# First products of the next stage's projection moved behind the MLP and the first layer's tail, borders reordered, block barriers dropped

### What is the reference?

```python
def mixer_output(u, v, h_b, o, w_s, b_s, ln_v_g, ln_v_b, hn_g, w_out):
    y_a = spatial_gating(u, v, w_s, b_s, ln_v_g, ln_v_b)
    y_b = head_norm(h_b, hn_g).astype(o.dtype) * jax.nn.sigmoid(o)
    return jnp.concatenate([y_a, y_b], axis=-1) @ w_out
def channel_mlp(h, w1, b1, w2, b2):
    return jnp.square(jax.nn.relu(h @ w1 + b1)) @ w2 + b2
def second_block(x, p, norm_g, w_in, ...):
    for i in range(DEPTH_2):                      # 2 layers
        h = rms_norm(x, norm_g[i])
        z = h @ w_in[i]
        z_a, z_b, z_c = split_cols(z, (RWKV_IN_WIDTH, DSA_IN_WIDTH, DIL_IN_WIDTH))
        y_a = rwkv7_branch(z_a, ...)
        y_b = dsa_branch(z_b, ...)
        y_c = dilated_branch(z_c, ...)
        x = x + jnp.concatenate([y_a, y_b, y_c], axis=-1) @ w_out[i]
        gate = jax.nn.sigmoid(rms_norm(x, ple_norm_g[i]) @ ple_w_gate[i])
        x = x + gate * (p[i] @ ple_w_proj[i])
    return rms_norm(x, final_norm_g)
```

### Which lines change?

1. No barrier ahead of a block but the first; semaphores are freed one block later.
2. The last tiles of projection `o`: all eight (before: six) are made in the recurrence's block, the last two kept in PSUM and squashed from there. The gating statistics, norms and gains of the first two tiles move from `mid` into the end of the recurrence's block; in `mid` those of later tiles are placed earlier, and the norm is made in place.
3. `mlp`: two of four sums of token operands move from the end of `mid` into `mlp`, and each up round starts with the two products that need no sum. The gain and offset of the second norm move from GpSimd to VectorE.
4. PSUM banks of `mlp` and `tail` are kept through to `win2`. Five tiles of the first chunk of `win2` (two for the second layer, behind the first layer's tail) are made ahead in them: in `mlp` four before the transposes of tile 6 and one between those of tiles 6 and 7.
5. The end of `dsa_attend` and the squares of the keys at the end of `win2` are placed in another order, and two steps of the recurrence `rwkv` start later.

```diff
     def block(self):
-
-        self.nc.all_engine_barrier()
+        Phase.blocks += 1
+        if Phase.blocks == 1:
+            self.nc.all_engine_barrier()
         return self.nc.Block()
...
-LATE_FROM = 2
+LATE_FROM = 0
...
+def mid_groups(act, M, n):
+    j = n % 2
+    act.wait_ge(M["var0"], START + n + 1)
+    act.activation(M["sd"][:, j, :], M["sd"][:, j, :], ACT.Sqrt).then_inc(M["sd0"], 1)
+    yield
+    sd, nb, v = M["sd"], M["nb"], M["uv"][n % 3][:, 1, :]
+    act.wait_ge(M["nb0"], START + n + 1)
+    act.activation(v, v, ACT.Identity, scale=sd[:, j, 4:5], bias=nb[:, j, 4:5]).then_inc(M["vn_scaled"], 1)
+    for q in range(4):
+        h = M["H"][:, MID_ORDER[n], 0, q * P:(q + 1) * P]
+        ins = act.activation(h, h, ACT.Identity, scale=sd[:, j, q:q + 1], bias=nb[:, j, q:q + 1])
+    ins.then_inc(M["hs_scaled"], 1)
+    yield
...
-    LATE = MID_ORDER[LATE_FROM:]
-    OPEN, EACH = 6, 2
+    LATE = MID_ORDER[2:] + MID_ORDER[:2]
+    OPEN, EACH = 8, 2
     TAKE_AFTER = {1: 1, 3: 2, 5: 3, 7: 4}
+    STORED = NT - 2
...
+                dve.wait_ge(M["const_in"], START + N_MID_CONST * DMA)
+                mid_statistics(dve, s, M, 0)
+                mid_statistics(dve, s, M, 1)
+                for n in range(2):
+                    mid_slopes(dve, s, M, n)
+                    mid_gains(dve, s, M, n)
...
+                def squash(n):
+                    k = STORED + n
+                    act.wait_ge(late_made, START + k + 1)
+                    act.activation(M["o"][:, n, :], acc[:, k % 2, :], ACT.Sigmoid).then_inc(M["sigmoid"], 1)
...
-                    if i == NT - 1:
-                        mid_squash(act, M, 0)
-                        mid_squash(act, M, 1)
                     if i in TAKE_AFTER:
                         take(TAKE_AFTER[i])
                 second(NT - 1)
-                take(len(LATE) - 1)
+                take(STORED - 1)
+                normed = [mid_groups(act, M, n) for n in range(2)]
+                for _ in range(2):
+                    for n in range(2):
+                        next(normed[n])
+                squash(0)
+                squash(1)
...
-            statistics(0)
-            slopes(0)
-            gains(0)
-            statistics(1)
-            slopes(1)
             rows_out(0)
-            gains(1)
             take(1, 0)
...
@@ -1314,16 +1370,16 @@
                     take(2, p - 2)
                 if p + 2 < NT:
                     statistics(p + 2)
+                if p + 2 < NT:
+                    slopes(p + 2)
                 if 0 <= p - 1 < DONE:
                     second(p - 1)
                 if p + 2 < NT:
-                    slopes(p + 2)
+                    gains(p + 2)
                 if 0 <= p - 1 < DONE:
                     slope(p - 1, 1, sd2r, nbr2)
                 if p == NT - 1:
                     token_sums()
-                if p + 2 < NT:
-                    gains(p + 2)
                 if p + 1 < NT:
                     take(1, p + 1)
...
+def hold_banks(nc, Z, name):
+
+    Z["held"] = ExitStack()
+    Z["bk"] = Z["held"].enter_context(nc.psum_tensor(name, [P, 8, COL], F32))
+    return Z["bk"]
+
...
-                gp.wait_ge(const_in, START + N_CONST * DMA)
-                for n in range(NT):
-                    gp.wait_ge(centered, START + n + 1)
-                    gp.tensor_tensor(t[n % 2][:, :], t[n % 2][:, :], rows[:, 2, :], ALU.mult).then_inc(b_ready, 1)
-                    gp.wait_ge(b_ready, START + n + 1)
-                    gp.tensor_tensor(t[n % 2][:, :], t[n % 2][:, :], rows[:, 3, :], ALU.add).then_inc(x2_ready, 1)
...
+                def gains(n):
+                    j = n % 2
+                    dve.wait_ge(centered, START + n + 1)
+                    dve.tensor_tensor(t[j][:, :], t[j][:, :], rows[:, 2, :], ALU.mult).then_inc(b_ready, 1)
+                    yield
+                    dve.wait_ge(b_ready, START + n + 1)
+                    dve.tensor_tensor(t[j][:, :], t[j][:, :], rows[:, 3, :], ALU.add).then_inc(x2_ready, 1)
+                    yield
...
                 weight_sums(0)
+                b12, b21, b22 = hT[:, LO, tok(0, 1)], hT[:, HI, tok(0, 0)], hT[:, HI, tok(0, 1)]
+                dve.tensor_tensor(b12, b22, b12, ALU.subtract)
+                dve.tensor_tensor(tsums[:, 2, :, :], b21, tsums[:, 1, :, :], ALU.subtract).then_inc(first_tsums, 1)
...
+                    product(b15[:, c1], a11, b11)
+                    product(b26[:, c1], a12, b21)
                     pe.wait_ge(summed, START + 2 * n + 1)
-                    product(b26[:, c2], s2, t2)
-                    product(b15[:, c2], s1, t1)
-                    product(b15[:, c1], a11, b11).then_inc(part, 1)
-                    product(b26[:, c1], a12, b21).then_inc(part, 1)
+                    product(b15[:, c2], s1, t1).then_inc(part, 1)
+                    product(b26[:, c2], s2, t2).then_inc(part, 1)
+                    if n == 0:
+                        pe.wait_ge(first_tsums, START + 1)
                     product(b74[:, c1], a21, b12)
...
+                def win_tile(u):
+                    if u == 0:
+                        pe.wait_ge(taken_a, START + 2 * WIN_AHEAD[0])
+                        pe.wait_ge(Z["win_w"][0], START + DMA)
+                    if u in (0, 2):
+                        pe.wait_ge(pair_copied, START + 7 + u // 2)
+                    else:
+                        pe.wait_ge(pair_summed, START + {1: 22, 3: 24, 4: 23}[u])
+                    for k in range(KC):
+                        mm = pe.matmul(bk[:, u if u < 3 else u + 1, 0:win_cols], hT[:, k, u * P:(u + 1) * P], win_wt[:, k, 0:win_cols], start=k == 0, stop=k == KC - 1)
+                    if u == WIN_AHEAD[0] - 1:
+                        mm.then_inc(win_made, 1)
+
...
-                for n in (6, 7):
-                    turn(n, 0, TURN)
-                    turn(n, 1, B5)
+                for u in range(4):
+                    win_tile(u)
+                turn(6, 0, TURN)
+                turn(6, 1, B3)
+                win_tile(4)
+                turn(7, 0, TURN)
+                turn(7, 1, B3)
+                pe.wait_ge(win_made, START + 1)
...
+                    yield
+                    yield
                     if ahead:
                         yield from scaled(n + 1)
...
-                DVE_AT = {2: 1, 3: 1, 4: 1, 5: 2, 6: 1, 7: 1}
+                DVE_AT = {2: 1, 5: 2}
...
+                    for _ in range(DVE_AT.get(m - LATE, 0)):
+                        next(opening)
                     if h == 1 and i >= 2:
                         rows_out(i - 2)
-                    for _ in range(DVE_AT.get(m - LATE, 0)):
-                        next(opening)
+                for _ in range(4):
+                    next(opening)
+                rows_out(NT - 2)
                 for _ in opening:
                     pass
-                rows_out(NT - 2)
                 rows_out(NT - 1)
...
-                        if u - 1 in ends_tile:
+                        before = u - 1 in ends_tile and p < NM // 2 - 2
+                        if before:
                             take_rows(ends_tile[u - 1])
                         for m in islice(ahead, 2 // len(of_pair[p])):
                             exps(m)
-                            if LATE <= m - 2 < LATE + 5:
+                            if m - LATE in (2, 3, 5):
                                 next(opening)
+                        if u - 1 in ends_tile and not before:
+                            take_rows(ends_tile[u - 1])
+                        if p == NM // 2 - 2:
+                            next(opening)
                     if p < len(KEPT):
                         take_kept(p)
+                next(opening)
                 take_rows(NT - 1)
...
+            def win_tile(u):
+                k = turn_index(3, u)
+                pe.wait_ge(Z["win_w"][l + 1], START + DMA)
+                pe.wait_ge(projected, START + 2 * NT)
+                pe.wait_ge(taken_a, START + k + 1)
+                pe.wait_ge(taken_v, START + k + 1)
+                for q in range(KC):
+                    mm = pe.matmul(wp[:, u, 0:win_cols], hT[:, q, u * P:(u + 1) * P], win_wt[:, q, 0:win_cols], start=q == 0, stop=q == KC - 1)
+                if u == WIN_AHEAD[l + 1] - 1:
+                    mm.then_inc(win_made, 1)
+
...
+                if p == NT + 1 and not last:
+                    for u in range(WIN_AHEAD[l + 1]):
+                        win_tile(u)
                 if two and not last:
...
+            if not last:
+                pe.wait_ge(win_made, START + 1)
...
+WIN_AHEAD = (5, 2)
...
+        bk = Z["bk"]
+        acc, tp, pair = bk[:, 0:RING, :], bk[:, RING, :].rearrange("p (k t) -> p k t", t=P), bk[:, RING + 1:8, :]
...
+                    if u < AHEAD:
+                        if q0 > 0:
+                            pe.sem_inc(made, 1)
+                        return
                     if q0 == 0:
```

(85 more changed lines are left out.)

113 lines of the change are left out of this document (66 added, 47 removed).

### What did one profiled run look like?

How to read it: one execution, slowest core, us unless ns; L and a number is a source line. 1 busy time by engine, 2 the same in 40 slices (tenths; PEclk the granted TensorE clock), 3 DMA queues, 4 the chain that set the end, 5 groups by cost and what they waited for, 6 DMA issues and landing times. The chain is left out here.

```text
span 3749.1 us, 57557 instructions
## 1 busy us (share of the span) xinstructions
PE 3496.2 (93%) x22856; PEld 2198.0 (59%) x22856; DVE 2162.8 (58%) x4623; ACT 1116.3 (30%) x2465; POOL 514.3 (14%) x324
## 2 busy tenths in 40 slices
PE   7999978999999997999998888998999998888998
PEld 5464444884478544655655776444655655777444
DVE  3255556446764574489977663342389977663343
ACT  2222344220122011320125555222330115555222
POOL 0020232000110010002221211210002221221210
PEclk9999989999999998999999999999999999999999
DMA  7343433234423443013333205111112332313310
GB/s 254 127 132 94 142 104 121 82 107 172 185 93 112 157 164 116 29 51 106 99 97 119 77 21 170 59 64 65 30 51 85 101 103 91 106 32 113 118 64 23
DMA packets 238730, 378.20 MB, mean 101 GB/s; under 512 B 30838, under 2 KB 168062, under 8 KB 237462
## 3 DMA queue, kind: packets, MB, share of 16 engines
q1 hardware_dynamic: 238478, 374.63, 30.3%
HBM read 291.89 MB, written 69.08 MB: 96 GB/s over the span
## 5 line engine op out<-in xcount | busy, mean ns | idle before, releaser
L3855 PE MATMUL win_acc<-across_room,across_hT 128*128 128x384 f32 (+3 forms) x2976 | 876.8, 455 | 3.8 <-PEq L83 3.8
L3855 PEld LDWEIGHTS win_acc<-across_room,across_hT 128*128 128x128 f32 x2976 | 543.4, 191 | 331.7 <-issue 14.9
L2828 DVE TENSOR_SCALAR_CACHE_REDUCE win_over<-d_sc,win_mid 128x384 uint8<-128x384 f32 (+5 forms) x384 | 337.9, 942 | 29.0 <-DVE win_mid L2839 28.6
L3693 PE MATMUL tail_wo<-tail_w_out,across_room 128*128 128x512 f32 x512 | 226.5, 596 | 6.1 <-DVE across_room L3525 6.1
L3916 ACT ACTIVATE layer_spare<-win_acc 128x384 f32<-128x384 f32 (+1 forms) x138 | 64.2, 465 | 550.0 <-PE win_acc L3855 550.0
L3704 PE MATMUL tail_wg<-tail_w_gate,across_room 128*128 128x512 f32 x512 | 224.5, 593 | 2.0 <-DVE across_room L3525 2.0
L1930 PE MATMUL mlp_bk<-across_hT,across_room 128*128 128x256 f32 x768 | 171.0, 379 | 0.0
L3693 PEld LDWEIGHTS tail_wo<-tail_w_out,across_room 128*128 128x128 f32 x512 | 96.7, 191 | 123.5 <-issue 123.5
L3704 PEld LDWEIGHTS tail_wg<-tail_w_gate,across_room 128*128 128x128 f32 x512 | 96.1, 190 | 117.1 <-issue 117.1
L1930 PEld LDWEIGHTS mlp_bk<-across_hT,across_room 128*128 128x128 f32 x768 | 146.1, 190 | 19.6
L3791 POOL TENSOR_TENSOR win_zp<-win_zp,layer_spare 128x3072 f32<-128x3072 f32 (+1 forms) x8 | 44.8, 5598 | 817.5 <-DMA win_zp<-s_z 817.5
(11 more groups left out here) (585 smaller groups left out, 6624.0 us busy)
## 6 DMA issues: line engine op xcount, KB each, us to landing
across_room<-in_w SPq DMA_DIRECT2D x96, 1024.0 KB, 6.9
across_room<-in_w_in SPq DMA_DIRECT2D x18, 1536.0 KB, 8.4
s_z<-layer_spare SPq DMA_DIRECT2D x14, 1536.0 KB, 7.2
across_room<-in_w_ada SPq DMA_DIRECT2D x8, 2048.0 KB
across_hT<-s_z SPq DMA_DIRECT2D x16, 832.0 KB, 4.7
win_zp<-layer_spare SPq DMA_DIRECT2D x8, 1344.0 KB
tail_w_out<-in_w_out SPq DMA_DIRECT2D x4, 2048.0 KB, 10.9
tail_w_gate<-in_ple_w_gate SPq DMA_DIRECT2D x4, 2048.0 KB, 19.9
```

The source lines that it names most:

```text
L2828: s.put(dve.tensor_scalar(over[q][:, :], sc[q][:, :], mid[:, q:q + 1], 0.0, ALU.is_gt, ALU.add, accum_out=cnt[:, q:q + 1]))
L3693: mm = pe.matmul(wo[:, c, :], yT[:, n % 2, q, :], W["out"][:, q, c * COL:(c + 1) * COL], start=q == 0, stop=q == KC - 1)
L3855: mm = pe.matmul(acc[:, u % RING, 0:w], hT[:, k, t * P:(t + 1) * P], wt[:, i % 2, k, 0:w], start=k == 0, stop=k == KC - 1)
```

### How fast was the old version?

| | before |
|---|---|
| time, median of 3 | 3755.13 us (3754.75 to 3756.08) |
| profiled execution: its time / its span | 3750.38 us / 3749.1 us |
| TensorE (PE) busy | 3496.2 us (93%) |
| VectorE (DVE) busy | 2162.8 us (58%) |
| ScalarE (ACT) busy | 1116.3 us (30%) |
| GpSimd (POOL) busy | 514.3 us (14%) |
| granted TensorE clock, mean | 0.978 |

### Faster or slower?

New time over old: 0.9716, so faster.

The changed kernel takes 3648.03 us (median of 3, 3647.16 to 3650.8) against 3755.13 us: ratio 0.9716, 95% interval 0.9694 to 0.9738. The profiled executions differ by 99.6 us in span (3749.1 to 3649.5); the profiled execution of before took 3750.4 us, that of after 3650.8, which is the rest.

The account below looks back on a forecast made before the run. The prediction took TensorE, busy 93% of the span, to bound the kernel and priced only the gaps where it stands still. Its terms summed to about -60 us, giving 3695 us, range 3672 to 3722, with 0.92 for faster.

Parts of the forecast that it names:

- Tiles made ahead: Behind the MLP five next-stage tiles fill TensorE's wait, net -18 us; behind the first layer's tail two tiles, -6.5 us.
- One step: At the MLP's end: four tiles (17.2 us) start only after the last sums free the banks, so transposes come some us later.
- the strongest way to a slower kernel: MLP rounds: second norm's gains on VectorE delay TensorE's sums, and the recurrence stretches in both layers; 3770 us, 0.04 for slower.
- The other fear: Recurrence `rwkv`: started two steps later, it stretches in both layers; part of the way to 3770 us, 0.04 for slower.
- Recurrence's end and gating: Two late tiles move into TensorE's 13.3 us wait at the recurrence's end, -11 us; earlier gains in later tiles, -5 us.
- MLP's start: At the MLP's start 7.17 us go to sums of tokens; two of four sums leave that path, -4 us.
- Sparse attention: Border of 7.3 us per layer: squares moved ahead and no barrier, -7 us in all; 8.5 us exponential waits at end, -4.
- Barriers: At the other borders: dropping each barrier saves an estimated half microsecond, -5 us in all.

### Why was the prediction right in its direction and wrong in its size?

The forecast was 3695 us, 60 us less, in a range that ended at 3672; measured were 3648 us, 107 us less. The main cause of the outcome is what was forecast: TensorE bounds this kernel, and work or order was put into the gaps where it stood still. Its idle time fell from 252.9 to 168.6 us, and the same matmuls took 15.3 us less, at a mean granted clock of 0.987 instead of 0.978. The forecast lacked 47 us, and more than half of them are one part that it held at nothing: with the MLP's second norm put back the changed kernel lost 25.0 us. Four other parts put back one by one cost 30.1 us (the tiles made ahead), 22.5 (the recurrence's end with the gating), 19.4 (the end of the sparse attention with the squares of the keys) and 13.6 (the barriers). Together the five are 110.6 us, for 107.1 won in all; that the two are close is no check, since the parts act on each other (with the second norm put back the MLP's rounds take 800.1 us, more than the 796.7 of before). The two token sums and the order of the products in the MLP's up rounds were not undone; nor were the two steps by which `rwkv` starts later.

- **Tiles made ahead (forecast 18 us behind the MLP, 6.5 behind the tail).** Right, a little low. Without them the kernel took 3678.15 us, with 16.10 us of idle time behind the MLP and 7.5 behind the tail. One step was wrong: the tiles were to delay the transposes by some us. The normed tile 6 is now there 16.0 us after the last product instead of 19.45, and four tiles of 16.18 us just fit. Its gain and offset take VectorE 2.6 us where GpSimd took 4.8, and its statistics now come ahead of the work on tile 7.
- **The MLP's second norm (forecast: nothing, and the strongest way to a slower kernel).** This is the step that failed most. The prediction priced nothing in the MLP's rounds, and in its case for a slower kernel it charged VectorE with the gains and saw the sums for TensorE's products delayed. It is the other way round: GpSimd's two operations of 2.3 to 2.9 us for each tile had held up VectorE's sums (2.32 us for an operation that takes 0.29 alone), and TensorE behind them. The rounds of the MLP became 13.1 us shorter, with TensorE's waits for sums at 1.0 us instead of 7.2 and for normed rows inside the rounds at none instead of 4.6. With gain, offset and their places put back the kernel took 3673.07 us, and the wait for sums was 9.0 us; how the 25.0 us divide between the engine and the places is open. Both waits stood in the profile of before; the prediction took only its largest rows. The Trainium skill, page "SBUF — State Buffer", section "SBUF: two separate sides", says that VectorE with two SBUF inputs and GpSimd share a port pair under an exclusive lock, so that the later one blocks fully; the 2.32 us against 0.29, ending with GpSimd's operation, agree. The other fear, that the recurrence `rwkv` stretches, did not come true: its stage took 228.9 and 229.9 us in the two layers, against 229.2 and 229.8.
- **Recurrence's end and gating (forecast 11 and 5 us).** Undone they cost 22.5 us. The wait of 13.3 us was priced rightly (11.4 us won there). Mis-sized was the gating behind it, 5 us for earlier gains in the later tiles: 15.4 us were won from the first gated product to the end of that stage, 10.4 of idle time and 5.0 of faster matmuls. The old order of the rounds alone costs 4.9 us locally, by the wait for taken rows and not by that for gated rows, and in all only 2.1, which can't be told from nothing; that the 5 us agree with it is luck. The rest was not taken apart: it goes with the head start of two tiles and the norm in place, by which the wait for gated rows (7.1 us in five rounds) went, and with matmuls that no longer run at the lower clock behind the long wait (1.13 us instead of 2.04 for the first), which were not priced.
- **MLP's start (forecast 4 us).** Its wait went from 7.17 to 4.28 us, 2.9 us won; what ends it now is the arrival of weights, not a sum. It was not tried by itself.
- **Sparse attention (forecast 7 us at its border, 4 at its end).** The mechanism was right, the size low: its end and the squares put back cost 19.4 us with no barrier in the kernel. The prediction counted idle time only, and about half of it (7 of 14.6 us at the borders, 4 of 8.5 at the ends); what is left of these waits is 4.1 and 0.4 us. With the old order 16 matmuls behind the border also took 7.77 us instead of 5.43.
- **Barriers (forecast half a microsecond each, 5 us in all).** The half microsecond was an estimate from no row. Put back they cost 13.6 us. The idle time at three kinds of border was 0.3 to 0.6 us more each, as estimated; 10.9 us of the 11.7 in the span are matmuls that took longer. The term that was missing is the clock behind a gap. It is not a sum of fixed prices: the five parts put back lengthen the matmuls by 7.4 to 13.5 us each, 49.7 together, and before they were only 15.3 us longer than after. What settles the level behind a short gap stays open: 16 matmuls took 8.27 us behind a border wait of 2.43 us with the barriers, and 5.43 us behind one of 2.07 us without.

### What carries over to other kernels?

Where one engine bounds a kernel at 93%, list all of its waits with their sums, short ones under many lines too, and price a gap with the slower matmuls behind it, not by its length alone. Tiles of the next stage that need only finished inputs cost nothing here while a chain of small operations ends the stage before. See first how long that chain is. Before moving an elementwise operation from GpSimd to VectorE is booked as a load, look at what VectorE's own operations take while GpSimd runs.
